# A hybrid decoder layer on one core: tile lag in the output projection, a reordered router opening, a last expert step in halves and quarters

**Trace summary.** How to read it: one execution, slowest core, us unless ns; L and a number is a source line. 1 busy time by engine, 2 the same in 40 slices (tenths; PEclk the granted TensorE clock), 3 DMA queues, 4 the chain that set the end, 5 groups by cost and what they waited for, 6 DMA issues and landing times.

```text
span 488.1 us, 7435 instructions
## 1 busy us (share of the span) xinstructions
PE 433.9 (89%) x2905; PEld 312.4 (64%) x2905; DVE 281.4 (58%) x589; ACT 156.9 (32%) x282; POOL 2.7 (1%) x12
## 2 busy tenths in 40 slices
PE   3999999999999999999949899998969999967184
PEld 2999999989998999998746254443524434523022
DVE  3669758778888547547374554535573627505015
ACT  6563556544445254445352110111000111101004
POOL 1100000000000000000000000000000000000000
PEclk9999999999999999999968999999979999989599
DMA  8793566777736368741791799999999999999952
GB/s 294 198 320 98 168 193 230 270 277 244 254 125 198 111 207 294 275 172 13 298 424 55 290 416 415 421 402 392 425 420 421 420 421 420 420 422 420 422 213 87
DMA packets 53621, 141.12 MB, mean 289 GB/s; under 512 B 8427, under 2 KB 39378, under 8 KB 41298
## 3 DMA queue, kind: packets, MB, share of 16 engines
q1 hardware_dynamic: 53298, 140.57, 76.4%
q10 hardware_dynamic: 288, 0.07, 0.1%
HBM read 139.58 MB, written 1.05 MB: 288 GB/s over the span
## 4 chain that ended last, share of the span: by engine, by line
PE 75%; DMA 15%; DVE 5%; ACT 2%; issue 1%; SPq 1%; DVEq 0%
PE bank L1769 16%; PE bank L1448 10%; PE bank L1449 9%; PE bank L1450 9%; PE bank L1806 6%; PE bank L1670 6%; DMA scratch<-in_w_exp_up 5%; DMA expert_slots<-in_w_exp_up 4%; DMA part_words<-in_w_exp_up 4%; PE bank L1738 2%; PE bank L1831 2%; PE bank L1739 2%; PE bank L1832 2%; DMA expert_slots<-in_w_in 2%; PE bank L1688 1%; PE bank L1686 1%
## 5 line engine op out<-in xcount | busy, mean ns | idle before, releaser
L1448 PE MATMUL bank<-act_hi,w_parts 128*128 128x256 f32 x384 | 111.6, 291 | 1.5 <-DVE act_lo L838 1.0
L1769 PE MATMUL bank<-expert_slots,merged_t 128*64 128x512 f32 (+1 forms) x352 | 90.9, 629 | 22.8 <-DMA expert_slots<-in_w_exp_up 12.4
L1450 PE MATMUL bank<-act_lo,w_parts 128*128 128x256 f32 x384 | 107.9, 281 | 0.0
L1449 PE MATMUL bank<-act_hi,w_parts 128*128 128x256 f32 x384 | 107.9, 281 | 0.0
L831 DVE TENSOR_TENSOR w_parts<-expert_slots,w_parts 128x1024 fp32r<-128x1024 f32 (+4 forms) x63 | 71.9, 1169 | 17.2 <-ACT w_parts L619 17.1
L1448 PEld LDWEIGHTS bank<-act_hi,w_parts 128*128 128x128 f32 x384 | 72.8, 190 | 4.0 <-DVE w_parts L831 2.1
L1449 PEld LDWEIGHTS bank<-act_hi,w_parts 128*128 128x128 f32 x384 | 72.4, 189 | 0.3
L1450 PEld LDWEIGHTS bank<-act_lo,w_parts 128*128 128x128 f32 x384 | 72.4, 189 | 0.0
L1769 PEld LDWEIGHTS bank<-expert_slots,merged_t 128*64 128x64 f32 (+1 forms) x352 | 27.7, 129 | 68.9 <-issue 68.5
L619 ACT ACTIVATE w_parts<-expert_slots 128x1024 fp32r<-128x1024 f32 (+4 forms) x63 | 62.0, 1021 | 24.6 <-issue 10.7
L1769 PE MATMUL bank<-scratch,merged_t 128*32 128x512 f32 (+1 forms) x96 | 45.9, 635 | 0.0
(11 more groups left out here) (277 smaller groups left out, 621.7 us busy)
## 6 DMA issues: line engine op xcount, KB each, us to landing
expert_slots<-in_w_exp_gate SPq DMA_DIRECT2D x22, 1024.0 KB, 11.3
expert_slots<-in_w_exp_up SPq DMA_DIRECT2D x22, 1024.0 KB, 13.3
expert_slots<-in_w_exp_down SPq DMA_DIRECT2D x22, 1024.0 KB, 23.7
expert_slots<-in_w_gate SPq DMA_DIRECT2D x16, 1024.0 KB, 6.0
expert_slots<-in_w_in SPq DMA_DIRECT2D x8, 1024.0 KB, 6.4
scratch<-in_w_exp_down SPq DMA_DIRECT2D x8, 1024.0 KB, 16.8
scratch<-in_w_exp_gate SPq DMA_DIRECT2D x6, 1024.0 KB, 16.7
scratch<-in_w_exp_up SPq DMA_DIRECT2D x6, 1024.0 KB, 17.9
```

What stands on the lines that cost most here:

```text
L1448: mm(dst, wh, xh, start=first, stop=False)
L1449: mm(dst, wl, xh, start=False, stop=False)
L1450: return mm(dst, wh, xl, start=False, stop=last)
L1769: ins = mm(bank[pair][at:at + width, :], x, wide(LOAD_OF[position, 0] % RING // 2, k), start=(k == 0), stop=(k == KD - 1), skip_group_chec ...
```

**Timings so far.**

| | us |
|---|---|
| median of 3 runs | 491.39 |
| lowest, highest | 490.46, 494.81 |
| the profiled execution | 490.07 |
| its span, first to last instruction | 488.1 |
| PE, DVE, ACT busy in it | 433.9, 281.4, 156.9 |
| mean granted clock | 0.959 |

**Task.**

```python
h = x + token_mixer(rmsnorm(x, norm1_g), ...)   # four branches, gated merge
                                                # merged @ w_out closes it
hn = rmsnorm(h, norm2_g)
# hierarchical router: 4 groups of 8 experts, top-1 group, top-2 experts in it
g_sel = top_1(hn @ w_rg + b_rg)
top_l, top_i = top_2((hn @ w_re + b_re) of that group)
wts = softmax(top_l) * p_group[g_sel]
# each token: sum over its two experts
y = sum_e wts[e] * ((silu(hn @ w1[e]) * (hn @ w3[e])) @ w2[e])
out = rmsnorm(h + y, final_g)
```

**Change tried.** It has these parts.

1. **Tile lag.** The output projection takes tile 0 of slice m and then tile 1 of slice m - 2 (`TILE_LAG`). Same 96 products; `part_done` counts with tile 1.
2. **Residual and low parts.** VectorE takes tile 0's residual, the router weights and tile 0's reciprocal before tile 1. ScalarE scales tile 0 before it copies its transposes, and tile 1 in the same loop turn. The low part of tile 1 moves from before the ranks to after the order's keys.
3. **First gather.** All 16 high products first, then the keys' columns, then 16 low products, into banks 4 to 7; the gather no longer waits for the low parts at its start.
4. **Expert order.** The router's weights are made between the places and the rows of the order. TensorE's wait for `order_ready` moves from ahead of step 0 to ahead of its first down product.
5. **Unused products** (`keep_awake`), whose results nobody reads: 8 of 256 columns after the logits, 3 of 256 after the counts, 6 of 512 before the last hidden product, 1 of 512 after it.
6. **Last step.** The loads of the last expert's gate and up, and of the last two experts' down matrices, are two transfers each of half the words, all first halves ahead of the second. The last hidden and down products wait for halves (`arrived(..., half)`, `down_last`). Pair 0 is scattered before the last hidden product, each quarter of the output with a bank of its own (`SCATTER_LAST`), pair 1 at the end.
7. **Quarters.** The final scaling and the stores are done by halves of a tile, four stores of 256 KB.

```diff
@@ sync
-                if kind == 0:
+                if position not in expert:
                     expert[position] = sp.value_load(LIST[0:1, position:position + 1], min_val=0, max_val=NE - 1)
                 freed(i)
-                load_expert(i, expert[position])
-
+                if i not in HALVED:
+                    load_expert(i, expert[position])
+                elif i + 1 in HALVED:
+                    for h in range(2):
+                        words = slice(h * SLOT // 2, (h + 1) * SLOT // 2)
+                        for which in (i, i + 1):
+                            position, kind, _ = LOADS[which]
+                            freed(which)
+                            sp.dma_start(ring_slot(which % RING)[:, words], (e_gate, e_up, e_down)[kind][expert[position]][:, words])\
+                                .then_inc(exp_in[which % RING] if h else s.first_down_half if kind == 2 else s.first_gate_half, 16)
...
@@ scalar
+                if t == 0:
+                    residual_root()
+                    residual_hi()
+                    transposed()
+                else:
+                    transposed()
+                    residual_root()
+                    residual_hi()
...
@@ vector
+            residual(0)
             dve.wait_ge(s.router_in, 32)
             dve.wait_ge(s.norm2_in, 16)
             V.tensor_tensor(WR, WR, G2.unsqueeze(2).to_broadcast([P, KD, 36]), ALU.mult).then_inc(s.wr_ready, 1)
...
+            residual_rstd(0)
+            residual(1)
+            residual_t(0)
+            residual_t(1)
+            residual_rstd(1)
...
-            residual_lo(1)
...
             quad(0)
             counts()
-            expert_order()
+            order_keys()
+            residual_lo(1)
+            order_places()
             router_weights()
+            order_rows()
             weigh_quad(0)
...
-            add_outputs(STEPS - 1)
+            add_outputs(STEPS - 1, SCATTER_LAST)
...
-                V.scalar_tensor_tensor(YOUT[:, t, :], H[:, t, :], RS[:, t:t + 1], FG, ALU.mult, ALU.mult)\
-                    .then_inc(s.out_ready, 1)
+                for half in range(2):
+                    c = slice(half * 512, half * 512 + 512)
+                    V.scalar_tensor_tensor(YOUT[:, t, c], H[:, t, c], RS[:, t:t + 1], FG[:, c], ALU.mult, ALU.mult)\
+                        .then_inc(s.out_ready, 1)
...
@@ tensor
+            for turn in range(KD + TILE_LAG):
+                if turn < KD:
+                    pe.wait_ge(s.w_lo, 2 * (NIN + NGATE) + turn + 1)
+                    pe.wait_ge(s.merge_split, turn + 1)
+                    ins = out_part(turn, 0)
+                    if turn == KD - 1:
                         ins.then_inc(s.tile_done, 1)
...
+                if turn >= TILE_LAG:
+                    out_part(turn - TILE_LAG, 1).then_inc(s.tile_done if turn == KD + TILE_LAG - 1 else s.part_done, 1)
...
+            def keep_awake(b, count, columns=512):
+
+                for _ in range(count):
+                    mm(bank[b][:, 0:columns], M[:, 0:P], M[:, 0:columns], start=True, stop=True)
+
+            keep_awake(0, 8, T)
             pe.wait_ge(s.sel_ready, 1)
...
+            keep_awake(0, 3, T)
...
+                if n == STEPS - 1 and pair == 1:
+                    keep_awake(pair, AWAKE)
                 for k in range(KD):
+                    if k % (KD // 2) == 0:
+                        for position, _, _ in tiles(n, pair):
+                            arrived(position, 0, k // (KD // 2))
+                            arrived(position, 1, k // (KD // 2))
...
+                    if n == 0 and pair == 0:
+                        pe.wait_ge(s.order_ready, 1)
...
+            def down_last(n, pair):
+
+                pe.wait_ge(s.hidt_sb, n * 2 + pair + 1)
+                for j in range(2):
+                    for position, _, _ in tiles(n, pair):
+                        arrived(position, 2, j)
+                    for half in range(2):
...
+                if not more:
+                    pe.wait_ge(s.o_free, n * 4 + 2)
+                    pe.wait_ge(s.hidt_sb, n * 2 + 1)
+                    for i in range(4):
+                        scatter_part(n, i, 0, SCATTER_LAST[i], True, False)
                 hidden(n, 1)
...
+                if not more:
+                    pe.wait_ge(s.y_split, n * 4 + 2)
+                    keep_awake(3, 1)
                 hidden_t(n, 1)
...
+                    down_last(n, 1)
+                    for i in range(4):
+                        scatter_part(n, i, 1, SCATTER_LAST[i], False, True).then_inc(s.o_ps, 1)
...
+            pe.wait_ge(s.hs_hi, TT)
+            pe.wait_ge(s.sel_chain, 2)
+            for k in range(KD):
+                for t in range(TT):
+                    mm(first_gather(k), xh4[:, t, k, :], SEL[:, t, :], start=(t == 0 and k % 2 == 0), stop=False, skip_group_check=True)
             pe.wait_ge(s.key_ready, 1)
...
-            pe.wait_ge(s.order_ready, 1)
             for n in range(STEPS):
                 step(n)
-            scatter(STEPS - 1)
```

More of the change, by code:

```diff
@@ L345, in trunk_kernel @@
         HT = (PA, PB, BRB, MISC)
+        SCATTER = (bank[4], bank[5], bank[4], bank[5])
+        SCATTER_LAST = (bank[4], bank[5], bank[6], bank[0])
         GATHER = (bank[6], bank[4], bank[5], bank[6])
@@ L1042, in _, with residual @@
                 split_lo(q)
-            for t in range(TT):
+            def residual(t):
                 dve.wait_ge(s.tile_done, t + 1)
@@ L1343, in slot_weights, with add_outputs @@
                 V.tensor_scalar(SELT[:, pair, :], bank[7][:, 0:T], 0.0, None, ALU.is_gt).then_inc(s.selt_sb, 1)
-            def add_outputs(n):
-                for t in range(TT):
-                    for half in range(2):
-                        c = slice(half * 512, half * 512 + 512)
-                        after(dve, s.o_ps, n * 4 + 2 * t + half + 1)
-                        V.tensor_tensor(H[:, t, c], H[:, t, c], bank[4 + half][:, :], ALU.add).then_inc(s.o_free, 1)
+            def add_outputs(n, banks=SCATTER):
+                for i, (t, half) in enumerate(OUT_ORDER):
+                    c = slice(half * 512, half * 512 + 512)
+                    after(dve, s.o_ps, n * 4 + i + 1)
+                    V.tensor_tensor(H[:, t, c], H[:, t, c], banks[i][:, :], ALU.add).then_inc(s.o_free, 1)
             def step(n, select_next=None, add_previous=True):
@@ L1808, in down @@
                 ins.then_inc(s.y_ps, 1)
+            def down_last(n, pair):
[3 more added lines that the diff above has]
+                        arrived(position, 2, j)
+                    for half in range(2):
+                        if j == 0:
+                            pe.wait_ge(s.y_split, n * 4 + half + 1)
+                        for position, at, width in tiles(n, pair):
+                            w = ring_slot(LOAD_OF[position, 2] % RING)[:, j * D + half * 512:j * D + half * 512 + 512]
+                            ins = mm(bank[2 + half][at:at + width, :], HTT[:, pair, j, at:at + width], w,
+                                     start=(j == 0), stop=(j == 1), skip_group_check=True)
+                        if j:
+                            ins.then_inc(s.y_ps, 1)
             def over_down(n, pair, half, j):
@@ L1864, in _ @@
                 .then_inc(s.columns_ps, 1)
-            gather_part(0, 2, bank[6])
-            gather_part(0, 3, bank[7])
+            pe.wait_ge(s.hs_split, TT)
+            for k in range(KD):
+                for t in range(TT):
+                    ins = mm(first_gather(k), xl4[:, t, k, :], SEL[:, t, :], start=False, stop=(t == TT - 1), skip_group_check=True)
+                if k % 2:
+                    ins.then_inc(s.gather_ps, 1)
             pe.wait_ge(s.places_ready, 2)
```

119 lines of the change are left out of this document (62 added, 57 removed).

**Outcome.** New time over old: 0.9839, so faster.

| | before | changed |
|---|---|---|
| median of 4 runs, us | 492.61 | 484.11 |
| lowest, highest | 490.46, 494.81 | 483.52, 485.79 |
| the profiled execution (its span) | 490.07 (488.1) | 485.79 (483.8) |
| mean granted clock | 0.959 | 0.982 |

The ratio is 0.9839, with a 95% interval of 0.981 to 0.9868: faster by 1.3 to 1.9%. The same kernel again, in another comparison, gave 484.58 at a ratio of 0.9873 (0.9851 to 0.9895). The forecast was 482.7, range 479.5 to 487.5. Size and sign came in as forecast. The two halves of the sum did not: the opening gave more, the tail less, and that the two errors have opposite signs is luck.

A forecast was written before the change was run, and what follows sets the result against it. A saturated stream of expert weights was taken to bound the kernel, so only opening and tail count one for one: 3.4 + 4.7 = 8.1 us, giving 482.0 from the profile, 483.3 from the median, 482.7 taken, range 479.5 to 487.5.

The forecast's parts named there:

- the opening: Up to the end of the first hidden product: whole stream 3.4 us earlier, bounds 2.5 and 4.2.
- the tail: From the landing of the last gate and up words to the end: gain 4.7 us, bounds 3.0 and 5.3.
- Bound: Second half is one saturated stream of expert weights; only the stretches before and after it are worth time one for one.
- Lag, router: Output projection's tile 0 complete 2.76 us earlier, margin 0.4 us in the last four turns; router starts 1.2 us earlier.
- Opening's clock: Unused products before ranks and gather: clock falls at 247.0, returns after 3.9 us of dense work; they cost 1.0 us.
- never low: Upper bound of the opening's gain, 4.2 us, if the clock never falls to 1.2 GHz there.
- Expert order, loads 8 to 16: Order's wait moves behind the first hidden product; later loads are covered by the idle queue before the stream: both nothing.
- Last down words: Last down product: second halves land at 470.8, product ends at 472.7 instead of 476.50, leaving 3.8 of 4.7 us.
- Quarters: End of the kernel: the last store is a quarter, saving at most 0.6 us, taken as 0.4 after 0.1 for split products.
- The opening's gain was not hidden: Rival: SP or TensorE's pace in steps 0 to 3 sets the stream; 4.7 us left, 486.0; chance 0.11.
- The halves did not land together: Rival: halves of the last loads land together and bring nothing, 1.8 us lost, 484.5; chance 0.10.
- The rivals in which the clock stays low: 1.2 GHz until the first hidden product: 489.9 to 491, chance 0.09; through that product too: 495.6 to 496.9, chance 0.05.

The follow-up runs named there:

- after_again: The changed kernel once more, unedited, in another comparison: 484.58 us, ratio 0.9873 to the kernel before.
- no_open_awake: The changed kernel without the 8 + 3 unused products of the opening: 487.12 us, ratio 0.9899 to the kernel before.
- open_only: The kernel before with parts 1 to 4 and the opening's 8 + 3 unused products, last step unedited: 489.12 us, ratio 0.9954.
- no_quarters: The changed kernel with final scaling and stores by whole tiles again, two stores of 512 KB: 483.26 us, ratio 0.9825 to the kernel before.
- best: The changed kernel with whole-tile stores and one more unused product of 512 columns in step 0: 483.16 us, ratio 0.9825 to the kernel before.
- awake_step0: The changed kernel with one more unused product of 512 columns in step 0, ahead of the first transposes: 484.05 us, ratio 0.986 to the kernel before.

**Why the prediction held, and where its steps did not.**

**Bound.** A saturated stream between two stretches that cost time one for one: held as far as the traces can tell. The stretch from slot 0's load to F is 186.6 to 190.3 us in all fourteen, 188.1 and 188.6 in the two whose opening has no gain, and it grows in no order with the opening's gain. Its spread of 3.7 us is the limit of that evidence.

**Lag, router.** Forecast 1.2 us earlier; measured 1.44 (7.48 to 6.04 after R). The thin margin of 0.4 in the last turns held, with no stall of TensorE.

**Opening's clock.** The term that was mis-sized is the overhang. I assumed the fall at 247.0 as in the earlier trace rows and counted 1.0 us of overhang from unused products at 1.2 GHz. In the profiled execution TensorE came to the unused products at 248.96 with the clock still at 1.0, and the case called "never low" (4.2) came: 4.1. In four of the eight others the fall did come, at 247.8 to 248.9, and the 8 products took 5.1 to 5.4 us, as the forecast had it. But they started 5.8 us after R and not 6.2 (6.1 in `after_again`), so they ended with the wait for the router, within 0.2 us. The first overhang was thus nothing at either clock, and the second 256.36 - 256.01 = 0.35 (the selection ends at 256.01). So the gain was 3.8 to 4.1 instead of 3.4 with and without the fall. What decides whether the clock falls there stays open. Where it fell without dense products behind, it stayed low longer: 246.95 to 260.6 before, 248.85 to 262.5 in `no_open_awake`.

**Gathers.** From the start of the high gather to that of the low one, four small products included, 2.39 us (forecast 2.4); from there to the row products 2.11 (1.9), and then 0.48 to the hidden product (0.5). That took 0.2 back.

**Expert order, loads 8 to 16.** At nothing, and nothing was seen of them: what TensorE waits for ahead of step 0's first down product is VectorE's evacuations (1.40 and 0.30 us), not the order.

**Clock at 1.0 in the last hidden product.** Forecast under 7.2: 7.12 or 7.13 in every profile with unused products.

**Last down words.** The term that was mis-sized. I took the end of the stream from where its bytes ran out (470.8), but what releases TensorE is a landing: before, the last load was issued at 445.1 and landed after 26.7 us, at 471.8, a us later. In the changed kernel landings kept their step, five MB at 2.49 us each after F. So the second halves came 12.44 after F and not 12.0. The product's own halves took 1.92, not 1.82. The adds gave back 0.15 (down end to last add 4.25, forecast 4.4). Last add: 18.6 after F, forecast 18.3.

**Quarters.** Forecast a gain of 0.4 less 0.1; measured 7.1 to 7.2 from the last add to the end, where the forecast had 6.3: 0.85 lost. The row for a half was the 2.6 us of a whole store; the first quarters do land in 2.1, about as a linear share of that row would have it, but the last one took 3.1.

Together the tail gave 3.4 to 3.5 instead of 4.7, within its bounds. Opening + 0.4 to + 0.7, tail - 1.25: a sum of 7.3 to 7.6 where 8.1 was forecast, and medians that differ by 8.5 and 6.8. The forecast was counted from a median of 491.39; the one beside the result was 492.61, so the 8.5 owes 1.2 us to the kernel before.

**Rivals.** The opening's gain was not hidden. The halves did not land together (two down waits, 2.26 apart), nor cost more per byte. The rivals in which the clock stays low did not come; without the unused products the first hidden product is 2.9 us later. (The time given for the first of them has a slip: 3.6 less 4.7 from 490.07 and 491.39 is 489.0 to 490.3.) What no rival named is that the last down product, which nobody edited in `open_only`, can meet a fall of the clock, at a price of 1.7 us in `open_only` and 1.1 in `no_quarters`.

**What to carry over.**

Where TensorE's work thins out ahead of work that sets the pace, cost the same step at both clocks, and look at more than one execution before you say which it has: here it fell in five of nine with the same opening, at two different places. The lag brought the dense unused products forward, and they held the clock or got it back for nothing while they fitted into a wait. When parts of a change are timed alone, look in their traces for a fall of the clock in code that nobody edited, and ask whether the intervals allow a verdict on the sum at all. And price the end of a stream by the landings of its transfers, not by its bytes.

**What was not expected.**

- The same products at the same place ran at 1.0 in one execution and at 0.5 in another: step 0's down products, which follow idle stretches of 1.40 and 0.30 us on TensorE, in two of six profiles without the extra product. The other four include the three whose clock had fallen within the first unused products; of the three in which it had not, two fell here. What links the two is open.
- One unused product of 512 columns there (about 0.5 us at full clock) went with a clock of 1.0 in both profiles that had it; in one of them, `best`, the clock had fallen in the opening.
- The last down product, 3.64 us at full clock, took 5.34 in two of fourteen profiles, once with the tail's unused products and once without.
- Stores of 512 KB landed after 2.6 to 2.7 us in three profiles (before, `open_only`, `no_quarters`) and after 3.7 to 3.9 in `best`. Of four stores of 256 KB the last landed after 3.1 to 3.2, the median after 2.1; in `awake_step0` all took 2.5 to 3.8. Both slow cases are kernels with the extra product in step 0; no reason was found.
- From slot 0's load to F the stream took 186.6 to 190.3 us for the same bytes. That spread is as large as most effects sought here.
